# Decode rows of two projections as plain fp32 products in column halves, and a new tile order in the output stage

## The diff under test

Decode rows are no longer split. A pair of K blocks gives two plain fp32 products, one in each half of the array's columns; their sums lie in the lower and upper 64 partitions of one bank, so ScalarE copies the upper half out and VectorE adds it. Weight buffers are therefore read by TensorE too, and loads into them wait for those products. In the output stage the tiles come in the order 0, 1, decode, 2, 3, the decode products stand within the first pass over K, tile 3 is cut in two around the decode tile's transposes, and the transposes of tiles 2 and 3 have four banks in all. In the down-projection's last three pairs the decode rows come first.

```diff
+def few_rows(pe, out, stationary, moving, start, stop):
+    for j in range(2):
+        last = pe.matmul(out[j * TS:(j + 1) * TS, :], stationary[j], moving[j], start=start, stop=stop, tile_position=(0, j * TS))
+    return last
...
 def output_phase(nc, name, w_out, g, b, next_up, keep):
+    ORDER = (0, 1, 4, 2, 3)
...
-        tps = [p.ps(f"tps{i}", [P, 512]) for i in range(2)]
+        tps = [p.ps(f"tps{i}", [P, 512]) for i in range(2)] + acc[4:6]
+        banks_of = {0: acc[0:2], 1: acc[2:4], 4: acc[4:6], 2: acc[0:2], 3: acc[2:4]}
...
                 if k >= 4:
-                    sp.wait_ge(low, 2 * (k - 4) + 3)
+                    sp.wait_ge(low, 2 * (k - 4) + 2)
+                    sp.wait_ge(pair_used, (k - 4) // 2 + 1)
...
+            def decode_products(k):
+                for h in range(2):
+                    cols, two = slice(h * 512, (h + 1) * 512), (k - 1, k)
+                    last = few_rows(pe, banks_of[NQ][h], [keep.mixT[:, i, SEQ:T] for i in two], [w[:, i % 4, cols] for i in two],
+                                    k == 1, k == KC - 1)
...
+            for k in range(KC):
+                pe.wait_ge(low, 2 * k + 2)
+                for t in range(2):
+                    products(t, k)
+                if k % 2:
+                    decode_products(k)
+            pe.wait_ge(summed, 2)
+            for k in range(KC):
+                products(2, k)
+            for t in range(2):
+                norm.turn(pe, t, tps)
+            pe.wait_ge(summed, 4)
+            for k in range(KC // 2):
+                products(3, k)
+            norm.turn(pe, NQ, tps)
+            for k in range(KC // 2, KC):
+                products(3, k)
+            for t in (2, 3):
                 norm.turn(pe, t, tps)
...
+            for h in range(2):
+                act.wait_ge(product, 2 * rank[NQ] + h + 1)
+                act.copy(upper[:, h, :], banks_of[NQ][h][TS:P, :]).then_inc(folded, 1)
...
+            take_in(0)
+            take_in(1)
+            norm.offset(dve, 0)
+            take_in(NQ)
+            norm.offset(dve, 1)
+            norm.offset(dve, NQ)
+            for t in range(2):
+                norm.low_part(dve, t, tps)
+            take_in(2)
+            norm.offset(dve, 2)
+            norm.low_part(dve, NQ, tps)
+            take_in(3)
+            norm.offset(dve, 3)
+            for t in (2, 3):
                 norm.low_part(dve, t, tps)
...
 def ffn_phase(...):
+    ORDER = (NQ,) + tuple(range(NQ))
...
                 if n >= 4:
                     sp.wait_ge(d_low, 2 * (n - 4) + 2)
+                    down_used(sp, n - 4)
...
                 for j in range(2):
-                    for t in range(NT):
-                        last = down(n, j, t)
+                    for t in range(NQ):
+                        down(n, j, t)
+                last = down_decode(n)
...
-            for t in range(NT):
+            for n in range(NF - LATE, NF):
+                pe.wait_ge(d_low, 2 * n + 2)
+                down_decode(n)
+            for t in range(NQ):
                 for n in range(NF - LATE, NF):
...
-                act.copy(hh[:, n % 3, :, 0:T], hid[:, 2 * f2:2 * f2 + 2, :]).then_inc(d_high, 1)
+                act.copy(hh[:, n % 3, :, 0:SEQ], hid[:, 2 * f2:2 * f2 + 2, 0:SEQ]).then_inc(d_high, 1)
...
+            def fold(h):
+                act.wait_ge(product, NT + h)
+                if h:
+                    act.wait_ge(summed, NT)
+                act.copy(upper, down_acc[NQ][TS:P, :]).then_inc(folded, 1)
...
+                if t == NQ:
+                    dve.wait_ge(half_in, h + 1)
+                    dve.wait_ge(folded, h + 1)
+                    dve.tensor_tensor(x, x, upper, ALU.add).then_inc(summed, 1)
```

More of the change, by code:

```diff
@@ L1605, with __init__ @@
 class Norm:
-    def __init__(self, p, keep):
-        self.keep = keep
+    def __init__(self, p, keep, order=tuple(range(NT))):
+        self.keep, self.rank = keep, [order.index(t) for t in range(NT)]
         self.stats = p.sb("stats", [P, NT, 2, 6])
@@ L1640, in gain @@
         dve.wait_ge(self.params_in, 32)
-        dve.wait_ge(self.aggr, t + 1)
+        dve.wait_ge(self.aggr, self.rank[t] + 1)
         dve.scalar_tensor_tensor(out=x, in0=x, scalar=self.mv[0:w, t, 0:1], in1=self.g[0:w, :],
@@ L1648, in offset @@
         x, r = self.keep.xtok[0:w, t, :], self.rstd[0:w, t:t + 1]
-        dve.wait_ge(self.root, t + 1)
+        dve.wait_ge(self.root, self.rank[t] + 1)
         dve.reciprocal(r, r).then_inc(self.inv, 1)
-        dve.wait_ge(self.inv, t + 1)
-        dve.wait_ge(self.gained, t + 1)
+        dve.wait_ge(self.inv, self.rank[t] + 1)
+        dve.wait_ge(self.gained, self.rank[t] + 1)
         dve.scalar_tensor_tensor(out=x, in0=x, scalar=r, in1=self.b[0:w, :], op0=ALU.mult, op1=ALU.add).then_inc(self.normed, 1)
@@ L1656, in root_of, with bank @@
         w = TILES[t][1]
-        act.wait_ge(self.aggr, t + 1)
+        act.wait_ge(self.aggr, self.rank[t] + 1)
         act.activation(self.rstd[0:w, t:t + 1], self.mv[0:w, t, 1:2], ACT.Sqrt, bias=self.keep.eps[0:w, :]).then_inc(self.root, 1)
     def wait(self, e, t):
-        e.wait_ge(self.normed, t + 1)
+        e.wait_ge(self.normed, self.rank[t] + 1)
+    def bank(self, n, banks):
+        return banks[n - 6] if n >= 6 and len(banks) == 4 else banks[n % 2]
     def turn(self, pe, t, banks):
@@ L1668, in turn @@
         for half in range(2):
-            n = 2 * t + half
-            if n >= 2:
+            n = 2 * self.rank[t] + half
+            if n >= 2 and (n < 8 or len(banks) == 2):
                 pe.wait_ge(self.low, n - 1)
@@ L1673, in turn @@
                 k = 4 * half + i
-                last = pe.transpose(banks[n % 2][:, i * P:i * P + w], self.keep.xtok[0:w, t, k * P:(k + 1) * P], self.keep.ident[0:w, 0:w])
+                last = pe.transpose(self.bank(n, banks)[:, i * P:i * P + w], self.keep.xtok[0:w, t, k * P:(k + 1) * P], self.keep.ident[0:w, 0:w])
             last.then_inc(self.turned, 1)
@@ L1680, in high_part @@
         for half in range(2):
-            n = 2 * t + half
+            n = 2 * self.rank[t] + half
             act.wait_ge(self.turned, n + 1)
             act.copy(self.keep.xh[:, 4 * half:4 * half + 4, lo:lo + w],
-                     banks[n % 2][:, :].rearrange("p (k c) -> p k c", k=4)[:, :, 0:w]).then_inc(self.high, 1)
+                     self.bank(n, banks)[:, :].rearrange("p (k c) -> p k c", k=4)[:, :, 0:w]).then_inc(self.high, 1)
     def low_part(self, dve, t, banks):
@@ L1689, in low_part @@
         for half in range(2):
-            n = 2 * t + half
+            n = 2 * self.rank[t] + half
             dve.wait_ge(self.high, n + 1)
             low_part(dve, self.keep.xl[:, 4 * half:4 * half + 4, lo:lo + w],
-                     banks[n % 2][:, :].rearrange("p (k c) -> p k c", k=4)[:, :, 0:w],
+                     self.bank(n, banks)[:, :].rearrange("p (k c) -> p k c", k=4)[:, :, 0:w],
                      self.keep.xh[:, 4 * half:4 * half + 4, lo:lo + w]).then_inc(self.low, 1)
+def few_rows(pe, out, stationary, moving, start, stop):
+    for j in range(2):
+        last = pe.matmul(out[j * TS:(j + 1) * TS, :], stationary[j], moving[j], start=start, stop=stop, tile_position=(0, j * TS))
+    return last
 def output_phase(nc, name, w_out, g, b, next_up, keep):
-    MT = KC * T + P - TS
+    ORDER = (0, 1, 4, 2, 3)
     with phase(nc, name) as p:
@@ L1703, in output_phase @@
         wl = p.sb("wl", [P, KC, D], F32R)
-        mh = p.sb("mh", [P, MT], F32R)
-        ml = p.sb("ml", [P, MT], F32R)
+        mh = p.sb("mh", [P, KC, SEQ], F32R)
+        ml = p.sb("ml", [P, KC, SEQ], F32R)
+        upper = p.sb("upper", [TS, 2, 512])
         w_in = [p.sem(f"w_in{k}") for k in range(KC)]
-        product, summed, high, low = (p.sem(n) for n in ("product", "summed", "high", "low"))
+        product, pair_used, summed, high, low, half_in, folded = (p.sem(n) for n in (
+            "product", "pair_used", "summed", "high", "low", "half_in", "folded"))
         acc = [p.ps(f"acc{i}", [P, 512]) for i in range(6)]
-        tps = [p.ps(f"tps{i}", [P, 512]) for i in range(2)]
-        norm = Norm(p, keep)
+        tps = [p.ps(f"tps{i}", [P, 512]) for i in range(2)] + acc[4:6]
+        banks_of = {0: acc[0:2], 1: acc[2:4], 4: acc[4:6], 2: acc[0:2], 3: acc[2:4]}
+        norm = Norm(p, keep, ORDER)
+        rank = norm.rank
         block = p.body.enter_context(nc.Block())
-        groups = ((0, 1), (2, 3), (4,))
-        mixed = keep.mixT[:, :, :].rearrange("p k t -> p (k t)")
         @block.sync
@@ L1722, in _ @@
             for s in range(2):
-                sp.wait_ge(low, 2 * (2 * s + 5) + 3)
+                sp.wait_ge(low, 2 * (2 * s + 5) + 2)
+                if s == 0:
+                    sp.wait_ge(pair_used, 3)
+                else:
+                    sp.wait_ge(product, 2 * rank[NQ] + 2)
                 keep.ring.load(sp, s, next_up[:, s * D_FF:s * D_FF + 2 * P])
@@ L1727, in _ @@
         def _(pe):
```

(116 more changed lines are left out.)

5 lines of the change are left out of this document (removed).

## What the kernel has to compute

```python
for layer in range(DEPTH):                     # 2
    ...                                        # mp, ms: mixed prompt and decode rows, width 1024
    mp, ms = mp @ w_out[j], ms @ w_out[j]      # 1024 x 1024
    xp = layer_norm(ALPHA * xp + mp, ln1_g[layer], ln1_b[layer])
    xs = layer_norm(ALPHA * xs + ms, ln1_g[layer], ln1_b[layer])
    fp, rp = conv_ffn(xp, zeros, ...)
    fs, rs = conv_ffn(xs, state_ffn[layer], ...)
    xp = layer_norm(ALPHA * xp + fp, ln2_g[layer], ln2_b[layer])
    xs = layer_norm(ALPHA * xs + fs, ln2_g[layer], ln2_b[layer])

def conv_ffn(x, prev, w_up, conv_w, conv_b, w_down):
    ext = jnp.concatenate([prev, x @ w_up], 1) # 1024 x 5632
    ...                                        # convolution of width 3 over the tokens
    gate, val = jnp.split(c, 2, axis=-1)
    return (jax.nn.gelu(gate) * val) @ w_down, ext[:, n:]   # 2816 x 1024
```

## Baseline

| | us |
|---|---|
| median of 3 runs | 2327.99 |
| the profiled execution's own time | 2335.24 |
| its span in the trace | 2333.4 |
| TensorE busy with products | 2028.1 (87%) |
| VectorE busy | 1229.4 (53%) |
| ScalarE busy | 898.0 (38%) |
| products of the down-projection, both layers (3 x 440) | 175.6, 173.1, 172.9 |
| products of the output stage, layer 0 (3 x 80) | 32.9, 32.4, 32.3 |

### Its profile

The page is one execution under the profiler, slowest core; times in us unless marked ns, Lnnn a source line. Parts: engine busy times, 40 slices in busy tenths (PEclk is TensorE's granted clock), DMA queues, the critical chain, the costliest instruction groups (busy, mean ns, idle before and its releaser), DMA issues. The chain is left out here.

```text
span 2333.4 us, 40659 instructions
## 1 busy us (share of the span) xinstructions
PE 2028.1 (87%) x15400; PEld 1704.6 (73%) x15408; DVE 1229.4 (53%) x2537; ACT 898.0 (38%) x1514; POOL 143.7 (6%) x429
## 2 busy tenths in 40 slices
PE   7995686658869999999898689799998789999997
PEld 5993365435659999988698556467765689999786
DVE  4223596866654555544622378544455555555445
ACT  2210453327513544433221267534444034543431
POOL 3001000000001111100000000000000001111000
PEclk9997899779989999999899589989999899999999
DMA  6356498334306556442134281123423056565421
GB/s 168 119 203 214 165 385 321 155 106 144 127 8 198 198 193 220 162 140 80 36 126 102 80 266 49 31 109 146 164 92 123 4 182 204 198 204 173 155 76 50
DMA packets 170014, 342.82 MB, mean 147 GB/s; under 512 B 38238, under 2 KB 106894, under 8 KB 165882
## 3 DMA queue, kind: packets, MB, share of 16 engines
q1 hardware_dynamic: 153470, 201.45, 27.1%
q10 hardware_dynamic: 12956, 85.06, 10.8%
q0 software_dynamic: 3456, 54.53, 5.8%
HBM read 313.44 MB, written 98.40 MB: 176 GB/s over the span
## 5 line engine op out<-in xcount | busy, mean ns | idle before, releaser
L235 PE MATMUL ffn_acc<-x_h,ffn_wh 128*128 128x288 f32 x1408 | 303.6, 297 | 11.3 <-DVE ffn_wl L227 11.3
L235 PE MATMUL ffn_acc<-x_l,ffn_wh 128*128 128x288 f32 x1408 | 303.0, 297 | 0.0
L235 PE MATMUL ffn_acc<-x_h,ffn_wl 128*128 128x288 f32 x1408 | 302.9, 297 | 0.0
L235 PEld LDWEIGHTS ffn_acc<-x_h,ffn_wh 128*128 128x128 f32 x1408 | 228.4, 190 | 11.8 <-DVE ffn_wl L227 11.7
L235 PEld LDWEIGHTS ffn_acc<-x_l,ffn_wh 128*128 128x128 f32 x1408 | 228.5, 190 | 0.0
L235 PEld LDWEIGHTS ffn_acc<-x_h,ffn_wl 128*128 128x128 f32 x1408 | 228.4, 190 | 0.0
L227 DVE TENSOR_TENSOR ffn_wl<-ring,ffn_wh 128x2048 fp32r<-128x2048 f32 (+1 forms) x88 | 154.3, 1755 | 74.4 <-ACT ffn_wh L2054 74.4
L2010 PE MATMUL ffn_acc<-ffn_wh,x_h 128*128 128x512 f32 x440 | 175.6, 399 | 10.4 <-DVE ffn_wl L227 10.4
L2011 PE MATMUL ffn_acc<-ffn_wl,x_h 128*128 128x512 f32 x440 | 173.1, 393 | 0.0
L2012 PE MATMUL ffn_acc<-ffn_wh,x_l 128*128 128x512 f32 x440 | 172.9, 393 | 0.0
L227 DVE TENSOR_TENSOR x_l<-ffn_hid,x_h 128x1152 fp32r<-128x1152 f32 x44 | 59.8, 1358 | 153.9 <-ACT x_h L2111 153.8
(11 more groups left out here) (424 smaller groups left out, 4098.7 us busy)
## 6 DMA issues: line engine op xcount, KB each, us to landing
out_s_b_kv<-state_b_kv ACTq DMA_DIRECT2D x80, 768.0 KB, 7.7
ring<-ffn_up SPq DMA_DIRECT2D x44, 1024.0 KB, 7.5
ring<-ffn_down SPq DMA_DIRECT2D x44, 512.0 KB, 3.4
sb_k<-state_b_kv SPq DMA_DIRECT2D x8, 2048.0 KB, 14.0
sb_v<-state_b_kv SPq DMA_DIRECT2D x8, 2048.0 KB
proj_ab_w<-w_in_ab SPq DMA_DIRECT2D x11, 1024.0 KB, 5.4
ring<-w_in_c SPq DMA_DIRECT2D x7, 1024.0 KB, 5.3
hT_ab<-proj_ab_stage ACTq DMA_DIRECT2D x22, 288.0 KB, 2.1
```

The source lines that it names most:

```text
L235: done = pe.matmul(o, weights, x, start=start, stop=stop)
```

## Expected

The prediction took TensorE to bound the kernel where the change acts. About 18 us from two down-projections and 20 us from two output stages, new costs hidden behind TensorE's other tiles, gave 2328 - 38 = 2290 us, range 2274 to 2311.

## On the chip

New time over old: 0.9887, so faster.

The kernel takes 2303.27 us (median of 4 runs, 2297.82 to 2307.72) against 2330.55 us beside it: a ratio of 0.9887, 95% interval 0.9851 to 0.9923. The forecast was 2290 us in a range of 2274 to 2311, so the direction and the range hold and the gain, 27 us, is smaller than the 38 to 40 us that the sum gave.

What follows compares the result with a forecast made beforehand.

Steps and rivals of the forecast that it cites:

- the output stages give about 20 us: Output stage, two layers: plain products, shorter stall and shorter tail together free about 10 us a stage, 20 us for two.
- the stall of 7.18 us: Output stage: TensorE stands still 7.18 us on VectorE's low parts; the new order should halve this, 3.5 us.
- the tail of 10.7 us: Output stage, last product to last low part: the new order should shorten 10.7 us to about 7.5, 3 us.
- the plain products' 3.9 us a stage: Output stage: plain decode products in 8 pairs a layer free 3.9 us a stage.
- the change frees 0.49 us a pair: Decode products: a pair falls from 1.36 us as six split products to 0.87 us as two plain ones.
- 18 us in the two down-projections: Down-projections, two layers: 38 pairs x 0.49, less a little for switching shape, is about 18 us.
- The price of 0.87 us: Attention stage: eight plain products take 3.49 us for four pairs, 0.87 us a pair, halves side by side.
- no gain in these three pairs: Down-projection: the last three of 22 pairs a layer have VectorE's normalisation chain behind them, so only 19 count.
- The fear for the other side: Decode pairs: lone pairs don't overlap, 54 lose 0.38 us each, against some 13 us kept; about 2336 us; slower 0.05.
- a little: Down-projections: unsized deduction for switching shape, taken from 38 x 0.49 to give about 18 us.

## Looking back

### Why the prediction was right on the direction and the range, and where its sum failed

**The main cause.** Most of the gain comes from the output stage's new order. With that order alone, and with all decode rows still in split products, the kernel took 2314.16 us against 2334.52 us (ratio 0.9898, interval 0.9867 to 0.993); the whole change has 0.9887 (0.9851 to 0.9923). In the traces the order alone shortens the two output stages from 83.4 and 84.4 us to 73.9 and 74.0 us, 19.9 us in all, and the whole change to 74.6 and 74.1 us. The down-projections gave 5.0 us. Which part of the order (the decode tile second, tile 3 cut in two, the four banks) gave how much wasn't tested.

**Right in the sum, partly by luck: the output stages give about 20 us.** They gave 19.1 us. The forecast named the stall of 7.18 us, in which TensorE waited for low parts that VectorE's program put behind the normalisation of two more tiles, and the tail of 10.7 us behind the last product. After the change these are 2.47 us and 8.5 us; with the order alone 1.05 us and 8.2 us (from 680.58 to 688.79 us). The stall was forecast to halve and fell by two thirds; the tail was forecast at 7.5 us. But the forecast gave the order only 13 us of the two stages and the plain products 8 us; the order alone gave 19.9 us. The two misses cancel, and that is luck.

A part of the order's gain was in no term of the forecast, the clock. In the kernel before, around the end of the stall and behind it, the granted clock was at the lower of its two levels, 1.2 GHz (0.50 of 2.4 GHz, the last but two of the columns):

```profile
669.00:675.00 6.00, 4.08 (x14) 3.63 (x15) 5.02 (x7) 1.17 (x2) 0.00 (x0) 0.50 0.01 3
```

Products there follow each other every 0.43 us and not 0.227 us, and the eight transposes take 1.94 us and not 1.03 us: by these lengths some 2 us of the first stage, an estimate. With the order alone the clock stayed at 1.00 around its stall of 1.05 us (665 to 671 us).

**Wrong within it: the plain products' 3.9 us a stage.** In the output stage the plain products stand in four groups of two pairs, and a group cost 2.13 us (a step of 7.57 us, of which 24 split products take 5.44 us) and not the 1.74 us of two pairs in a closed stream: again 0.39 us for the insertion. With split products in their place the step took 8.16 us. So TensorE came to its first transposes 2.6 us earlier, and not 3.9 us. In the profiled execution of the change none of it shows at the stage's end: 1.4 us went into a longer wait for VectorE at the second tile's transposes, which wait for VectorE's low parts of the first tile, and a lower clock took back more than the rest (8.2 us and not 6.6 us from these transposes to the decode tile's). Where the clock held, some of it does show. In four kernels with the same output stage and other down-projections, the five stages with a mean granted clock of 0.92 or 0.93 took 72.1 to 72.2 us, against 73.9 and 74.0 us with the order alone (0.92). So the plain products are worth 1.7 to 1.9 us a stage there, and nothing in the four stages with a mean of 0.89 (74.0 to 74.6 us), two of them the changed kernel's own; one at 0.90 took 73.3 us.

**Wrong: the step "the change frees 0.49 us a pair", which made 18 us in the two down-projections.** They gave 5.0 us. The price of 0.87 us was read where eight plain products follow each other, and in the down-projection one pair stands alone between split products over the whole array. There it takes 1.24 us of the step (6.68 us, of which the prompt tiles take 5.44 us), against 1.36 us for the six split products: 0.12 us freed, and 0.23 us where transposes follow, 3.5 us a layer. The missing 0.37 us is paid once for each insertion: with the pairs of two steps put together, two steps took 13.02 us and not 13.36 us. Neither the number format nor the 64 columns cost it alone; the plain products in a column half do. Plain products over the whole array took 1.77 us a pair (1.72 us for their records), split products over 64 columns 1.38 us (1.36 us), and plain products in one column half 2.13 us (1.72 us). In the two mixes without the cost the weight load at each switch started together with the record before it; in the two with it, it started 0.32 us behind that record on the way in and 0.52 us on the way out, together with its own product. What the array does at that switch no record shows.

On this the Trainium skill, page "TensorEngine Tiling (Array Packing)", section "Key Properties", says that changing the tiling mode, and not just the tile, drains TensorE. The loads at the switches agree with that for plain products in column halves, at just under 0.4 us an insertion. For split products over 64 columns, whose records also alternate between 128*128 and 128*64, no drain shows (1.38 us against 1.36 us); whether these change the tiling mode no record shows.

**The rest of the down-projection's 5.0 us.** Decode rows now come first in the last three pairs and need the last split weights at once: TensorE waits 1.82 us there and not 1.05 us, and then, at the lower clock, runs nine products at 0.43 us. That end, from the last weights to the end of layer 1, is 31.0 us (2274.93 to 2305.9) and was 30.1 us (2303.26 to 2333.4). The forecast was right to count no gain in these three pairs; it cost about 0.9 us.

**The fear for the other side was half right.** The forecast's rival was that a lone pair between whole-array products doesn't overlap and costs 1.74 us, which made the kernel slower by its sum. The halves do overlap: with both products in one half the pair cost 0.89 us more. But a lone pair is dearer than in a stream: the forecast took off "a little" for that, and it took 0.49 - 0.12 = 0.37 us of each pair in the second half.

### What to carry to other kernels

A price read from a closed stream holds for a stream; before it is used for a lone insertion, count the switches into and out of it, and measure the step with it and without it. Put products of an odd shape together where the buffers allow it, and then look what else waits for those buffers. Where TensorE stalls on VectorE, look first at the order of VectorE's own program: reordering gave about 20 us here, cheaper products on TensorE 5 us in the two down-projections and at most 1.9 us in each output stage.

### What the runs showed of the hardware that was not expected

Plain fp32 products in a column half between whole-array products cost just under 0.4 us an insertion (0.37 us with both halves, 0.39 us for two pairs together, 0.41 us with one half), while neither plain products over the whole array (0.05 us) nor split products over 64 columns (0.02 us) do. Why is open.

The output stage with identical code took 72.1 us to 74.6 us in ten stages of five executions, and the clock goes with it. Busy time of the first output stage as a whole, the clock as the last but two of the columns: in the changed kernel, in the kernel whose down-projection puts two pairs together, and with the order alone:

```profile
613.60:688.20 74.60, 61.65 (x264) 44.75 (x264) 48.18 (x68) 21.86 (x33) 0.11 (x1) 0.89 0.25 82
```

```profile
617.30:689.50 72.20, 59.34 (x264) 43.02 (x264) 48.05 (x68) 21.86 (x33) 0.10 (x1) 0.93 0.25 84
```

```profile
619.70:693.60 73.90, 62.55 (x281) 51.01 (x281) 47.25 (x66) 20.96 (x31) 0.10 (x1) 0.92 0.27 81
```

By stretch, in the changed kernel and then with the order alone:

```profile
656.00:660.00 4.00, 2.03 (x14) 1.54 (x12) 3.93 (x6) 1.07 (x2) 0.00 (x0) 1.00 0.01 2
660.00:663.00 3.00, 2.50 (x13) 2.13 (x14) 2.17 (x5) 1.12 (x2) 0.00 (x0) 0.83 0.00 0
663.00:666.00 3.00, 3.00 (x10) 2.34 (x9) 2.85 (x7) 0.26 (x1) 0.00 (x0) 0.60 0.02 5
```

```profile
670.00:673.00 3.00, 3.00 (x15) 2.47 (x14) 2.94 (x6) 0.00 (x0) 0.00 (x0) 1.00 0.00 0
```

After the stall of 2.47 us the granted clock fell to a mean of 0.60 of 2.4 GHz, part of it at the lower level of 1.2 GHz, where products follow each other every 0.43 us. From the second tile's transposes to the decode tile's it took 668.70 - 660.50 = 8.2 us, and 674.36 - 667.77 = 6.6 us with the order alone, where the stall was 1.05 us. The fall is not certain: in the kernel with two pairs together the same stall of 2.47 us was followed by 6.6 us (664.15 to 670.74), at a granted clock of 1.00. Why the clock falls in one execution and not in the next stays open.
